# Out-of-range places for the padding rows of the experts' scatter-add

**Profile.** One profiled execution on the slowest core, in us unless ns is written; L12 is line 12 of the kernel. 1 busy time (PEld: TensorE's weight loads), 2 busy tenths in 40 slices (PEclk: granted clock), 3 DMA queues, 4 the chain that ended last, 5 costly groups with the idle time before them and its releaser, 6 DMA issues.

```text
span 1330.7 us, 14803 instructions
## 1 busy us (share of the span) xinstructions
PE 1233.5 (93%) x4482; PEld 652.6 (49%) x4483; DVE 544.6 (41%) x1314; ACT 248.9 (19%) x480; POOL 290.8 (22%) x203
## 2 busy tenths in 40 slices
PE   7997979999999989999999999999999999998580
PEld 2244548888544544444444444444444444443230
DVE  0248966555266643333333333333333333332125
ACT  2024354444300111111110111111101111110011
POOL 1026746000000012222212222222222222221112
PEclk9899999999999999999999999999999999999795
DMA  9804319100200369999999999999999999977634
GB/s 359 345 1 189 127 64 366 54 0 0 96 32 21 138 241 331 354 355 337 339 344 331 334 340 347 338 333 339 340 338 337 330 330 345 334 238 214 218 104 142
DMA packets 60967, 323.52 MB, mean 243 GB/s; under 512 B 12162, under 2 KB 12162, under 8 KB 32386
## 3 DMA queue, kind: packets, MB, share of 16 engines
q1 hardware_dynamic: 41348, 270.62, 51.8%
q0 software_dynamic: 19584, 52.46, 19.5%
HBM read 299.44 MB, written 42.47 MB: 257 GB/s over the span
## 4 chain that ended last, share of the span: by engine, by line
PE 83%; DVE 8%; DMA 5%; ACT 2%; issue 2%; SPq 0%; DVEq 0%; POOLq 0%; POOL 0%; ACTq 0%
PE psum L1020 35%; PE psum L1026 19%; PE psum L948 5%; PE psum L916 4%; PE psum L1109 4%; PE psum L996 4%; DVE stat L1248 3%; PE psum L878 3%; DMA acc_rows<-xm,sidx 3%; PE psum L810 2%; PE psum L938 2%; DMA xm<-h_rows,gidx 1%; PE psum L1121 1%; PE psum L902 1%; ACT ring L656 1%
## 5 line engine op out<-in xcount | busy, mean ns | idle before, releaser
L1020 PE MATMUL psum<-ring,lnr 128*128 128x512 f32 x1088 | 480.1, 594 | 0.1
L1020 PEld LDWEIGHTS psum<-ring,lnr 128*128 128x128 f32 x1088 | 202.1, 191 | 229.4 <-issue 229.4
L1026 PE MATMUL psum<-ring,vr 128*128 128x512 f32 x544 | 253.0, 608 | 4.3 <-DVE vr L1622 2.8
L1520 DVE SCALAR_TENSOR_TENSOR pmix<-psum,iw,pmix 128x256 f32<-128x256 f32 x64 | 30.9, 483 | 371.7 <-ACT pmix L767 371.7
L1026 PEld LDWEIGHTS psum<-ring,vr 128*128 128x128 f32 x544 | 99.2, 192 | 105.8 <-issue 104.1
L555 POOL DMA_INDIRECT acc_rows<-xm,sidx x64 | 102.6, 1603 | 150.7 <-DVE xm L1543 123.6
L1543 DVE TENSOR_TENSOR xm<-psum,bc 128x1024 f32<-128x1024 f32 x64 | 78.4, 1225 | 113.3 <-PE psum L1026 113.3
L758 ACT ACTIVATE lnr<-psum 128x512 f32<-128x512 f32 x128 | 69.5, 594 | 269.2 <-PE psum L1109 269.2
L499 POOL TENSOR_TENSOR bc<-ring,bc 128x4096 f32<-128x4096 f32 x8 | 72.9, 9115 | 124.3 <-ACT ring L656 124.3
L767 ACT ACTIVATE pmix<-psum 128x256 f32<-128x256 f32 x64 | 24.6, 384 | 388.8 <-PE psum L1020 388.8
L546 POOL DMA_INDIRECT xm<-h_rows,gidx x32 | 33.5, 1048 | 218.8 <-DVE gidx L1515 218.8
(11 more groups left out here) (229 smaller groups left out, 1136.1 us busy)
## 6 DMA issues: line engine op xcount, KB each, us to landing
ring<-in_w_gate_dram SPq DMA_DIRECT2D x68, 1024.0 KB, 6.3
ring<-in_w_up_dram SPq DMA_DIRECT2D x68, 1024.0 KB, 8.9
ring<-in_w_down_dram SPq DMA_DIRECT2D x68, 1024.0 KB, 9.9
ring<-in_w_mod_dram SPq DMA_DIRECT2D x8, 2048.0 KB, 7.4
ring<-in_w_mod_dram SPq DMA_DIRECT2D x8, 1024.0 KB, 11.0
xres<-in_x_dram SPq DMA_DIRECT2D x2, 2048.0 KB, 9.6
ring<-in_w_in_dram SPq DMA_DIRECT2D x1, 4096.0 KB, 24.8
ring<-in_w_out_dram SPq DMA_DIRECT2D x1, 4096.0 KB, 13.8
```

The costliest lines, as they stand in the source:

```text
L1020: last = mm(PS[bank].rearrange("p (u f) -> p u f", u=2), lhs(c), w[:, :, c, :], start=(c == 0), stop=(c == DC - 1))
L1026: last = mm(PS[bank + q], lhs[:, P * c:P * c + P], w[:, c, 512 * q:512 * q + 512], start=(c == 0), stop=(c == 1))
```

**Timings so far.**

| | before |
|---|---|
| time of the three runs | 1336.11, 1333.23, 1336.05 us; median 1336.05 us |
| span of the profiled execution | 1330.7 us |
| busy share of the span | PE 93%, DVE 41%, POOL 22%, ACT 19% |
| queue of the gathers and adds (q0) | 19584 packets, 52.46 MB, 19.5% of 16 engines' span |
| queue of the loads and stores (q1) | 41348 packets, 270.62 MB, 51.8% |
| HBM | 299.44 MB read, 42.47 MB written |
| L555, issue of an add | 64 times, mean 1603 ns on GpSimd |
| L546, issue of a gather | 32 times in the largest group, mean 1048 ns |

**Task.**

```python
SEQ, D_MODEL, N_EXPERTS, TOP_K, EXPERT_FF = 512, 1024, 64, 8, 256
...
xpad = jnp.concatenate([xt, jnp.zeros((1, D), xt.dtype)], axis=0)

def expert_block(out, blk):
    tok, wr, e = blk
    rows = xpad[tok]
    y = (jax.nn.silu(rows @ w_gate[e]) * (rows @ w_up[e])) @ w_down[e]
    return out.at[tok].add((y * wr[:, None]).astype(out.dtype)), None

routed, _ = lax.scan(expert_block, jnp.zeros((T + 1, D), xt.dtype), ...)
shared = (jax.nn.silu(xt @ ws_gate) * (xt @ ws_up)) @ ws_down
return (routed[:T] + shared).reshape(B_, L, D)
```

**Modification.** The list (`iw`) holds a token's number minus 512, which is negative, and 0 in a padding slot. Before, token t gets place t, and padding slot s gets place 512 + s, one of 128 spare rows behind the accumulator. After, padding gets place 512 with the limit at 511, so that the DMA leaves the row out. The spare rows, the store that filled them, and one of two small VectorE instructions for each list go away; GpSimd waits for the places by a semaphore of their own.

```diff
-    acc_rows = nc.dram_tensor("acc_rows", [SEQ + P, D], F32, kind="Internal").ap()
+    acc_rows = nc.dram_tensor("acc_rows", [SEQ, D], F32, kind="Internal").ap()
...
-            sp.dma_start(acc_rows[SEQ:SEQ + P, :], ysb[(NT - 1) % 2]).then_inc(sh_pad, 16)
...
             def scatter(e, m):
                 pool.wait_ge(y_out, e + 1)
+                pool.wait_ge(places_done, e + 1)
...
-                                             in_=ysb[m % 2], in_offset=None, bounds_check=SEQ + P - 1,
+                                             in_=ysb[m % 2], in_offset=None, bounds_check=SEQ - 1, oob_is_err=False,
                                              compute_op=ALU.add).then_inc(scattered, 16)
...
-            for w in (*sh_st, sh_pad):
-                pool.wait_ge(w, 16 if w is sh_pad else 8 * NT)
+            for w in sh_st:
+                pool.wait_ge(w, 8 * NT)
...
-                                             in_=ysb[0], in_offset=None, bounds_check=SEQ + P - 1,
+                                             in_=ysb[0], in_offset=None, bounds_check=SEQ - 1, oob_is_err=False,
                                              compute_op=ALU.add).then_inc(ov_scat, 16)
...
-                V.tensor_scalar(tcol[:, m % 2:m % 2 + 1], iw[:, 2 * m:2 * m + 1], 0.0, con[:, C_SLOT:C_SLOT + 1], ALU.is_ge, ALU.mult).then_inc(sid_c, 1)
-                dve.wait_ge(sid_c, e * 2 + 1)
-                V.scalar_tensor_tensor(sidx[:, m % 2:m % 2 + 1], iw[:, 2 * m:2 * m + 1], float(SEQ), tcol[:, m % 2:m % 2 + 1], ALU.add, ALU.add).then_inc(sid_c, 1)
-                dve.wait_ge(sid_c, e * 2 + 2)
+                V.tensor_scalar(sidx[:, m % 2:m % 2 + 1], iw[:, 2 * m:2 * m + 1], float(SEQ), None, ALU.add).then_inc(places_done, 1)
```

More of the change, by code:

```diff
@@ L163, in build @@
         iw = sb("iw", 8)
-        tcol = sb("tcol", 2)
         gidx = sb("gidx", 4, U32)
@@ L266, in build @@
             "sc_done", "masked", "pos_mm", "posm_done", "ov_col", "ov_tr", "ov_done"))
-        sh_gu, sh_sig, sh_h, sh_tr, sh_hT, sh_dn, sh_y_read, sh_y, sh_pad = (sem(n) for n in (
-            "sh_gu", "sh_sig", "sh_h", "sh_tr", "sh_hT", "sh_dn", "sh_y_read", "sh_y", "sh_pad"))
+        sh_gu, sh_sig, sh_h, sh_tr, sh_hT, sh_dn, sh_y_read, sh_y = (sem(n) for n in (
+            "sh_gu", "sh_sig", "sh_h", "sh_tr", "sh_hT", "sh_dn", "sh_y_read", "sh_y"))
         sh_st = [sem("sh_st0"), sem("sh_st1")]
@@ L273, in build @@
         gathered = [sem(f"gathered{i}") for i in range(4)]
-        scattered = sem("scattered")
+        scattered, places_done = sem("scattered"), sem("places_done")
         ov_w, ov_wd = ([sem(f"ov_{n}{i}") for i in range(2)] for n in ("w", "wd"))
@@ L281, in build @@
         f_st, f_norm, f_out, f_stored = sem("f_st"), sem("f_norm"), sem("f_out"), sem("f_stored")
-        dve_c, pool_c, hid_c, sid_c, ovd_c, att_c, f_in, f_mul = (sem(n) for n in (
-            "dve_chain", "pool_chain", "hidden_chain", "sidx_chain", "over_chain", "att_chain", "f_in", "f_mul"))
+        dve_c, pool_c, hid_c, ovd_c, att_c, f_in, f_mul = (sem(n) for n in (
+            "dve_chain", "pool_chain", "hidden_chain", "over_chain", "att_chain", "f_in", "f_mul"))
         x_v = a["x"].rearrange("o (t p) d -> p (o t) d", p=P)
@@ L1532, in places @@
                     dve.wait_ge(scattered, e * 16 - 16)
-                V.tensor_scalar(tcol[:, m % 2:m % 2 + 1], iw[:, 2 * m:2 * m + 1], 0.0, con[:, C_SLOT:C_SLOT + 1], ALU.is_ge, ALU.mult).then_inc(sid_c, 1)
-                dve.wait_ge(sid_c, e * 2 + 1)
-                V.scalar_tensor_tensor(sidx[:, m % 2:m % 2 + 1], iw[:, 2 * m:2 * m + 1], float(SEQ), tcol[:, m % 2:m % 2 + 1], ALU.add, ALU.add).then_inc(sid_c, 1)
-                dve.wait_ge(sid_c, e * 2 + 2)
+                V.tensor_scalar(sidx[:, m % 2:m % 2 + 1], iw[:, 2 * m:2 * m + 1], float(SEQ), None, ALU.add).then_inc(places_done, 1)
             def rows_out(e, m):
                 if is_int(e) and e < 2:
-                    for w in (*sh_st, sh_pad):
-                        dve.wait_ge(w, 16 if w is sh_pad else 8 * NT)
+                    for w in sh_st:
+                        dve.wait_ge(w, 8 * NT)
                 dve.wait_ge(dn_mm, e + 1)
@@ L1611, in part @@
                     dve.wait_ge(ov_xtr, j + 1)
-                    dve.wait_ge(ovd_c, j * 4 + 1)
+                    dve.wait_ge(ovd_c, j * 3 + 1)
                     dve.wait_ge(ov_info, j + 2)
                     over_indices(j + 1)
-                dve.wait_ge(ovd_c, j * 4 + 1)
+                dve.wait_ge(ovd_c, j * 3 + 1)
                 dve.wait_ge(ov_gu, j + 1)
@@ L1618, in part @@
                 V.scalar_tensor_tensor(gw_t, PS[0][:, 0:FF], over_w, sg_t, ALU.mult, ALU.mult).then_inc(ovd_c, 1)
-                dve.wait_ge(ovd_c, j * 4 + 2)
+                dve.wait_ge(ovd_c, j * 3 + 2)
                 times_up(hrow[0], PS[0]).then_inc(ov_h, 1)
@@ L1625, in part @@
                 dve.wait_ge(ov_turn, j + 1)
[L1626 to L1629, removed]
+                V.tensor_scalar(sidx[:, 0:1], over_i, float(SEQ), None, ALU.add).then_inc(ovd_c, 1)
+                dve.wait_ge(ovd_c, j * 3 + 3)
                 dve.wait_ge(ov_dn, j + 1)
```

**Forecast.** TensorE was taken to pace the experts' loop, so only adds behind it could gain, the experts' at most about 10 us of TensorE idle time. Gains of 6.5, 1.2 and 0.5 us, together 8, gave 1328 us, range 1323 to 1334.

**Outcome.** The edit hardly moved the run time (-0.36%).

Over 20 runs of each kernel the changed kernel took 1326.92 us (median; 1324.03 to 1332.9) and the kernel before 1332.76 us (1328.78 to 1338.91). The ratio, that of the means, is 0.9964, with a 95% interval of 0.9952 to 0.9976. That is 0.36% or about 4.8 us faster (3.2 to 6.4 us); the two medians are 5.8 us apart. The profiled execution spans 1324.8 us, against 1330.7 us.

The account below looks back on a forecast made before the run.

Parts of the forecast that it names:

- The loop gives nothing back: Experts' loop: TensorE is busy for 540.00 of 540 us, so the 60 or so adds inside give no gain.
- The three last experts' adds shorten to 8, 5 and 6 us and bring the next gather 6.5 us forward: Behind the loop: adds of 12.06, 6.27 and 10.60 us shorten, the gather lands near 1238.5 us, a gain of 6.5 us.
- The last add falls from 6.19 to about 5 us and is wholly on the path: Last part's add, at the kernel's end: shortens from 6.19 to about 5 us, a gain of 1.2 us.
- Small gains of 0.5 us at the other parts: Other parts, behind the loop: small gains that may bring 0.5 us together.
- The strongest way to no change: Adds: rows left fall on few DMA engines, or most of 6.2 us is fixed; time stays 1335 us; same 0.16.
- The way to a slower kernel: GpSimd: skipping lengthens issue by 1 us for each of seven adds behind the loop, 1342 us; chance of slower 0.04.

**Why the prediction was right in its direction and too large.**

**The loop gives nothing back: right.** The prediction said that TensorE sets the pace in the experts' loop and that DMA time saved buys nothing. The DMA share of the loop fell from 1.02 to 0.88 and TensorE stayed busy for 540.00 of 540 us. The changed execution was 2.48 us ahead of that of the kernel before already at 430.69 us, ahead of all that was changed, and 2.48 us ahead still at 1203.20 us, near the end of the loop.

**The three last experts' adds shorten to 8, 5 and 6 us and bring the next gather 6.5 us forward: this step failed.** The prediction took that gather for the first part's; it fetches the second part's rows, which TensorE transposes ahead of the first part's down matmuls, so they waited for it all the same. The adds took 10.82, 5.97 and 10.07 us, against 12.06, 6.27 and 10.60, and the gather landed 1.54 us sooner. There were two errors in it.

The first and larger one was to scale an add's length with its rows. Two of the adds are long because 2 or 3 MB of the parts' weights are loaded beside them: with these loads cut to a sixteenth they took 6.2 and 7.14 us instead of 10.82 and 10.07, with the same rows. The Trainium skill, "DMA: Bandwidth & Descriptors", section "Issuing engines are not separate DMA queues", says that transfers of all issuing engines run on the same 16 DMA engines and interleave; the 6.2 and 7.14 us of that run agree. The middle add, which had at most the last 0.5 MB of a load beside it, hardly changed: its 46 rows took 3.50 us where 128 took 3.81.

The second was to let the third add start earlier while the loads stayed where they were. In the kernel before they start at 1226.95 us, and I had the add landed near 1230, mostly ahead of their traffic. But the loads wait for the second part's index list, and that came earlier too. The timeline of the changed kernel, first load and add:

```profile
1223.35 0.33 SPq L442 DMA_DIRECT2D ring<-in_w_gate_dram  x1
...
1224.28 1.55 POOL L554 DMA_INDIRECT acc_rows<-xm,sidx  x1 [5.33 <-DMA acc_rows<-xm,sidx]
```

The first load starts 0.93 us ahead of the add, as in the kernel before (0.81 us, 1226.95 and 1227.76). Less the 2.48 us by which this execution was ahead anyway, the load came 1.1 us earlier and the add 1.0 us. Both moved together, so the add met the same traffic. They aren't bound to each other for good: with the loads cut to a sixteenth the adds ahead were shorter, and this add was issued 0.84 us ahead of the first load.

**What came earlier there was mostly taken back by TensorE's clock.** After the idle time in front of the gather's landing (10.09 us in the kernel before, 9.69 us in the changed one) TensorE runs at the lower of its two clock levels, 1.2 instead of 2.4 GHz: a granted clock of 0.50. The stretch of the transposes and that of the eight down matmuls of the first part, in the kernel before (length, PE busy, granted clock, DMA share, GB/s):

```profile
1245.00:1248.10 3.10, 2.40 (x10) 0.50 0.00 0
1248.15:1253.28 5.13, 5.12 (x13) 0.72 0.01 3
```

and in the changed kernel:

```profile
1241.00:1244.10 3.10, 2.40 (x10) 0.50 0.00 0
1244.14:1250.52 6.38, 6.38 (x13) 0.57 0.01 4
```

The same matmuls take 3.67 us at full clock. They started earlier and more of them ran at 1.2 GHz, so 1.25 of the 1.54 us were gone. The kernel that leaves out rows in the experts' adds alone showed the same (6.02 us), and took 1330.58 against 1331.75 us, ratio 0.9993 with an interval up to 1.0003. These are single profiled executions, but those of all seven kernels with the full weight loads agree: where the experts' adds wrote all rows these matmuls took 5.13, 5.36 and 5.49 us, and where they left out the padding 6.02, 6.07, 6.38 and 6.41 us.

**The last add falls from 6.19 to about 5 us and is wholly on the path: right, a little more.** It took 4.64 us, with 27 rows to write.

**Small gains of 0.5 us at the other parts: too small.** Between the first part's result and the fourth's the changed kernel gained 1.8 us. A part's add is issued 1.9 us ahead of the next gather and delayed it. With rows left out in the parts' adds alone, the two gathers took 3.95 and 3.57 us instead of 4.82 and 4.58, TensorE idled 1.01 and 0.62 us in front of their transposes instead of 1.88 and 1.64, and the third part's down matmuls ran at full clock (3.67 instead of 5.25 us). That last 1.6 us isn't shown to come from the parts' adds, as the third part's matmuls took 3.67 us also where rows were left out in the experts' adds alone. In the full change they took 3.67 us too, but those of the fourth part took 5.12 us instead of 3.69, which gave 1.4 us back. Three kernels with the full change, as it is or with one thing more changed, showed this (5.12, 5.25 and 5.29 us), and five that keep the spare rows and the second VectorE instruction didn't (3.69 us each); why isn't known.

**The strongest way to no change** was that the rows left sit in the first slots and an add hardly shortens. The experts' adds did hardly shorten: the one with next to no loads beside it fell from 6.27 to 5.97 us. Whether the slots are the reason stays open; with the tokens spread over the list it took 5.56 us, and the kernel no less time. It didn't hold for the parts' adds, which have 3 to 33 rows and went from a median of 6.1 to 4.4 us. **The way to a slower kernel**, a longer issue on GpSimd, didn't happen: 1611 ns against 1603 ns for an expert's add.

**The time itself came near partly by luck.** 1328 us was the median of three runs, 1336.05, less 8. Over 20 runs the kernel before took 1332.76 us, and 8 us less than that is 1324.8, against 1326.92 measured. A start that was 3.3 us too high and a gain that was too large nearly cancelled.

The main cause of the measured gain is the four further parts' adds: with rows left out in them alone the kernel took 1327.63 us, against 1332.35 us before (ratio 0.9958, 0.9942 to 0.9975), as much as the full change. Behind the loop its trace is 4.3 us shorter: 1.5 us at the last add, 1.9 us at two gathers behind the other parts' adds and 1.6 us at the third part's matmuls, less 0.7 us lost at other places. The 1.6 us aren't shown to be the adds' doing. The spare rows, the store that fills them and the second VectorE instruction have no share that can be seen: with all three kept and the rows left out the kernel took 1327.72 us, ratio 0.9961 (0.9944 to 0.9977). The last experts' adds, from which I had expected 6.5 of 8 us, brought no gain that can be told from none.

**What to carry to other kernels.**

Ask of each transfer on the path what else moves beside it: one that waits among larger transfers doesn't get shorter with its own bytes. Cutting the neighbour's size in an experiment shows this at once. When a wait is shortened, other transfers may move with it, so their collision has to be worked out again at the new times. And here the nearly empty lists gained from leaving out their padding (6.1 to 4.4 us an add), while a half-full one gained next to nothing (6.27 to 5.97).

**What the runs showed of the hardware.**

- A row that is left out isn't free of a packet. In the changed kernel 4608 packets of 8 bytes stand in the place of the padding rows' 4096-byte packets, with a median of 9 ns each; a written row's packet in these adds took 327 to 328 ns. GpSimd's issue stays at 1.6 us.
- A 4096-byte packet of an ordinary load or store took 159 ns (median), half of an add's.
- Five adds with no load or only the end of one beside them took 2.46 to 2.48 us more, from issue to landing, than from their first row's start to their last row's end: 6.27 - 3.81 and 6.19 - 3.71 with 128 rows, 5.97 - 3.50 and 5.56 - 3.09 with 46, 4.64 - 2.17 with 27. That part didn't depend on the number of rows.
- With 3 MB of weight loads started 0.93 us ahead, the first of an add's 54 rows started 4.81 us behind its issue; with those loads cut to a sixteenth and started 0.84 us behind it, 2.14 us.
